# Conditioning columns and gate chunks of a streaming-encoder block moved to other stages

### What does this kernel compute?

```python
ada = c_act @ w_ada + b_ada                 # 9 x 1024 conditioning values from silu(c)
(sh1, sc1, g1, sh2, sc2, g2, sh3, sc3, g3) = jnp.split(ada, 9, axis=-1)
h = modulate(rmsnorm(x), sh1, sc1)
x = x + 0.5 * g1 * swiglu(h, ffn1_w_in, ffn1_w_out)
h = modulate(rmsnorm(x), sh2, sc2)
q_lat, kv_lat, k_pe, ca_q, ca_k, ca_v, gate_a, gate_b = split(h @ w_in)
y_a = mla_attention(q_lat, kv_lat, k_pe) @ w_branch_a
y_b = chunk_attention(ca_q, ca_k, ca_v, rel_bias) @ w_branch_b
x = x + g2 * ((sigmoid(gate_a) * y_a + sigmoid(gate_b) * y_b) @ w_out)
h = modulate(rmsnorm(x), sh3, sc3)
x = x + 0.5 * g3 * swiglu(h, ffn2_w_in, ffn2_w_out)
out = rmsnorm(x)
```

### What does the change do?

Columns 40 to 71 go into tiles 3 to 6 of the first feed-forward, eight a tile, with tile 2's plan for the next tile's norm. Fourteen gate chunks go between the last 28 items of the last tile's chunk attention; the other 50 are spread over the key groups from 24 to the 25th from the end. Gate weights and h2 are loaded ahead of the first key pair, and one store of chunk-attention results ahead of the waits. The first tile pair starts with four steps of tile 0, and its second tile is loaded later. The merge's thA and mA lie where latent probabilities lay, and its first activation waits for the last product. The V halves are copied by one instruction instead of two. Some buffers change place.

```diff
 def norm_plan(f, t):
-    if f == 0 and t == 2:
+    if f == 0 and 2 <= t <= 6:
         return {20: (0,), 21: (1, 2)}, 3, 3
 def after_adds(f, t, m):
-    if f == 0 and t == 2:
+    if f == 0:
         return {6: range(1, 6), 7: (6,)}.get(m, ())
+def ada_of(t):
+    return range(24, 40) if t == 2 else range(8 * t + 16, 8 * t + 24) if 3 <= t <= 6 else range(0)
+def ada_j0(t):
+    return 3 if t == 2 else 11
 def aw(c):
-    if c < 40:
-        return XB[1][:, 1024 * (1 + c % 3):1024 * (2 + c % 3)]
-    return awB[:, c % 2 * 1024:(c % 2 + 1) * 1024]
+    return XB[(ada_tile(c) + 1) % 2][:, 1024 * (1 + c % 3):1024 * (2 + c % 3)]
 def pair_step(s):
-    return s % 4 // 2, s // 4 * 2 + s % 2
+    return (s // 4, s % 4) if s < 8 else (s % 4 // 2, s // 4 * 2 + s % 2)
...
+GATES_1, GATES_1_AT = 14, 12
+def gates_by(x):
+    return 8 * GATES_1 + max(0, (min(x, len(MLA) - 25) + 1 - GATES_AT) * (512 - 8 * GATES_1) // (len(MLA) - 24 - GATES_AT))
+def gate_item(g):
+    return GATES_1_AT + 2 * g + 1
+def gate_bank(g):
+    return PS[5 + g % 3] if g < GATES_1 else PS[2 + g % 2]
...
-                if i == 4:
+                if i == 7:
                     e.dma_start(out=x01[:, :].rearrange("p (k c) -> p k c", c=512), ...
...
+            store_o(NT - 2, 3)
             e.wait_ge(SM["st_pj"], 144 * NT)
...
-            load_pair(0)
+            for u in range(2):
+                e.dma_start(out=WGA[:, 4096 * u:4096 * (u + 1)], in_=wbf[U_WIN + 4 + u]).then_inc(SM["wga_in"], 16)
             for t in range(2):
                 e.dma_start(out=h2[t][:, :], in_=h2D[t]).then_inc(SM["h2_in%d" % t], 16)
-            store_o(NT - 2, 3)
+            load_pair(0)
             for i in range(4):
                 store_o(NT - 1, i)
-            for u in range(2):
-                e.dma_start(out=WGA[:, 4096 * u:4096 * (u + 1)], in_=wbf[U_WIN + 4 + u]).then_inc(SM["wga_in"], 16)
...
 # TensorE, first_part: at each item p of the last tile
+                        elif p >= GATES_1_AT:
+                            gate_steps(min(8 * GATES_1, 4 * (p + 1 - GATES_1_AT)))
 # TensorE, latent_attention: after each key group x
-                    if x >= GATES_AT:
-                        gate_step()
+                    gate_steps(gates_by(x))
 # ScalarE, merge, n == 0
-                    for i in range(4):
-                        e.wait_ge(SM["st_oa%d" % i], 16 * NT)
+                    e.wait_ge(SM["pv_full"], len(MLA))
 # VectorE, halves
-                for hh in range(2):
-                    i = e.tensor_copy(...)   # one half each
+                return e.tensor_copy(...)    # both halves
 # VectorE, gate_copy: unchanged but for the bank, now also after each second item of the last tile
                 if g >= 2:
                     e.wait_ge(SM["st_ga%d" % (g % 2)], 16 * (g // 2))
-                e.tensor_copy(out=gst[g % 2][:, :], in_=PS[2 + g % 2][:, :]).then_inc(SM["ga_set"], 1)
+                e.tensor_copy(out=gst[g % 2][:, :], in_=gate_bank(g)[:, :]).then_inc(SM["ga_set"], 1)
```

More of the change, by code:

```diff
@@ L245, in build_program @@
         sql = at("sql", 3 * 512, BF16, M_ACT + 8192)
-        rec = [at("rec%d" % i, 512, F32, M_ACT + 12288 + 2048 * i) for i in range(2)]
+        rec = [at("rec%d" % i, 512, F32, M_W1 + 77824 + 2048 * i) for i in range(2)]
         rtA = at("rtA", 512, F32, M_ACT + 16384)
@@ L261, in build_program @@
         oAs = at("oAs", 2048, BF16, M_ACT + 16384)
-        cB = at("cB", 1024, F32, M_W2 + 32768)
-        awB = at("awB", 2 * 1024, F32, M_W2 + 36864)
         h2 = [at("h2%d" % b, 4096, BF16, M_X + 16384 + 8192 * b) for b in range(2)]
@@ L271, in build_program @@
         mg = [at("mg%d" % b, 4096, BF16, M_ACT + 8192 * b) for b in range(2)]
-        thA, mA, mB = (at(n, 512, F32, M_ACT + 16384 + 2048 * i) for i, n in enumerate(("thA", "mA", "mB")))
+        thA, mA, mB = (at(n, 512, F32, m) for n, m in (("thA", M_W1 + 79872), ("mA", M_W1 + 77824), ("mB", M_ACT + 20480)))
         thB = at("thB", 512, F32, M_W1 + 86016)
@@ L351, in next_norm, with ada_tile @@
             return f == 0 or t + 1 < NT
-        ADA_J0 = 3
-        ADA_HEAD = 6
+        def ada_of(t):
+            return range(24, 40) if t == 2 else range(8 * t + 16, 8 * t + 24) if 3 <= t <= 6 else range(0)
+        def ada_j0(t):
+            return 3 if t == 2 else 11
+        def ada_tile(c):
+            return 2 if c < 40 else (c - 16) // 8
         def aw(c):
@@ L361, in aw @@
                 return aw0[:, c % 6 * 1024:(c % 6 + 1) * 1024]
-            if c < 40:
-                return XB[1][:, 1024 * (1 + c % 3):1024 * (2 + c % 3)]
-            return awB[:, c % 2 * 1024:(c % 2 + 1) * 1024]
+            return XB[(ada_tile(c) + 1) % 2][:, 1024 * (1 + c % 3):1024 * (2 + c % 3)]
         def aw_slot(c):
-            return c // 2 % 3 if c < 24 else c % 3 if c < 40 else c % 2
+            return c // 2 % 3 if c < 24 else c % 3
         def c_place(c):
-            return c0[:, :] if c < 24 else XB[1][:, 0:1024] if c < 40 else cB[:, :]
+            return c0[:, :] if c < 24 else XB[(ada_tile(c) + 1) % 2][:, 0:1024]
         def pair_step(s):
-            return s % 4 // 2, s // 4 * 2 + s % 2
+            return (s // 4, s % 4) if s < 8 else (s % 4 // 2, s // 4 * 2 + s % 2)
         def row1(m):
@@ L423, in build_program, with gate_group @@
         DONE = (0, 7, 1, 6, 2, 5, 3, 4)
+        GATES_1, GATES_1_AT = 14, 12
         GATES_AT = 24
+        def gates_by(x):
+            return 8 * GATES_1 + max(0, (min(x, len(MLA) - 25) + 1 - GATES_AT) * (512 - 8 * GATES_1) // (len(MLA) - 24 - GATES_AT))
+        def gate_group(g):
+            return next(x for x in range(-1, len(MLA)) if gates_by(x) >= 8 * (g + 1))
+        def gate_item(g):
+            return GATES_1_AT + 2 * g + 1
+        def gate_bank(g):
+            return PS[5 + g % 3] if g < GATES_1 else PS[2 + g % 2]
         def key_groups(t):
@@ L515, in sync_program @@
                         e.wait_ge(SM["out%d" % k], stored(0, t - 1))
+                if ada_of(t):
+                    first = ada_of(t)[0]
                     e.wait_ge(SM["c_out"], 16)
-                    e.dma_start(out=c_place(24), in_=cD.partition_broadcast(128)).then_inc(SM["c_in"], 16)
-                    for c in range(24, 40):
-                        if c >= 27:
+                    e.dma_start(out=c_place(first), in_=cD.partition_broadcast(128)).then_inc(SM["c_in"], 16)
+                    for c in ada_of(t):
+                        if c >= first + 3:
                             e.wait_ge(SM["aw_sum"], c - 2)
                         load_aw(c)
-                    e.wait_ge(SM["aw_sum"], 40)
+                    e.wait_ge(SM["aw_sum"], ada_of(t)[-1] + 1)
                 for k in range(8):
@@ L636, in sync_program @@
                 e.dma_start(out=WGB[:, 4096 * u:4096 * (u + 1)], in_=wbf[U_WIN + 6 + u]).then_inc(SM["wgb_in"], 16)
[L639 to L642, removed]
             def load_ga(t, m):
@@ L667, in sync_program @@
                         else:
-                            e.wait_ge(SM["aw_sum"], 72)
                             load_hb(0)
@@ L682, in sync_program @@
                     e.dma_start(out=oAD[t][:, p * 512:(p + 1) * 512], in_=oAs[:, s * 512:(s + 1) * 512]).then_inc(SM["st_oa%d" % s], 16)
-                    if gt < NT and groups_before(n) >= GATES_AT + 64 * (gt - 1):
+                    if gt < NT and gate_group(8 * (gt - 1) - 1) < groups_before(n):
                         e.wait_ge(SM["ga_full"], 8 * (gt - 1))
@@ L687, in sync_program @@
                         gt += 1
[L688 to L691, removed]
                     if p == 3 and q == 4:
@@ L779, in gpsimd_program, with store_gate @@
             e.memset(vs[:, :], 1.0).then_inc(SM["one_set"], 1)
+            def store_gate(g):
+                e.wait_ge(SM["ga_set"], g + 1)
+                e.dma_start(out=gaD[g // 8][:, (g % 8) * 512:(g % 8 + 1) * 512], in_=gst[g % 2][:, :]).then_inc(SM["st_ga%d" % (g % 2)], 16)
             def square_sum_rows(t, i):
@@ L819, in gpsimd_program @@
                                 rotate_sum(w + 1, name)
+                    else:
+                        for g in range(GATES_1):
+                            if gate_item(g) + 1 == p:
+                                store_gate(g)
             e.wait_ge(SM["cpv_full"], ca0(NT))
@@ L822, in gpsimd_program @@
                 e.dma_start(out=QC[1][hh][96:100, :], in_=maskr[1]).then_inc(SM["qm_in1"], 16)
[L824 to L828, removed]
+            for g in range(sum(gate_item(g) + 1 < 40 for g in range(GATES_1)), 64):
+                if g >= GATES_1 and (g - GATES_1) % 4 == 0 and NMU + NT + (g - GATES_1) // 4 < NU - U_WIN:
+                    cast(NMU + NT + (g - GATES_1) // 4)
+                store_gate(g)
             for i in range(N_CASTS):
@@ L908, in first_pair @@
                     t, j = pair_step(s)
-                    if s % 4 == 0:
-                        e.wait_ge(SM["w1_in%d" % (s // 4)], 16)
```

(64 more changed lines are left out.)

### What did one profiled run look like?

One profiled execution on the slowest core, in us unless ns is written; L12 is line 12 of the kernel. 1 busy time (PEld: TensorE's weight loads), 2 busy tenths in 40 slices (PEclk: granted clock), 3 DMA queues, 4 the chain that ended last, 5 costly groups with the idle time before them and its releaser, 6 DMA issues.

```text
span 3408.5 us, 48048 instructions; the slowest of 8 cores (3393.7 to 3408.5 us)
## 1 busy us (share of the span) xinstructions
PE 3201.6 (94%) x15426; PEld 1468.4 (43%) x15426; DVE 1534.5 (45%) x2082; ACT 1541.7 (45%) x2207; POOL 165.4 (5%) x308
## 2 busy tenths in 40 slices
PE   2999999999998989859999999899999999999998
PEld 0444444444444555424444443344444444444443
DVE  3313433333337776735566554455523333333332
ACT  3112233333335767768788888222323322332231
POOL 0000000000011111100000000000000000000000
PEclk9999999999999999989999999999999999999999
DMA  9744233223254344384646241576541011101100
GB/s 246 124 97 139 96 81 84 58 70 81 75 164 119 85 95 106 80 232 143 177 127 169 70 139 44 191 238 201 157 162 50 10 41 50 50 8 43 50 25 25
DMA packets 152948, 358.16 MB, mean 105 GB/s; under 512 B 33281, under 2 KB 57089, under 8 KB 142466
## 3 DMA queue, kind: packets, MB, share of 16 engines
q1 hardware_dynamic: 139458, 272.76, 25.6%
q0 software_dynamic: 13248, 82.32, 11.3%
HBM read 301.27 MB, written 132.65 MB: 127 GB/s over the span
## 4 chain that ended last, share of the span: by engine, by line
PE 83%; DMA 5%; ACT 4%; DVE 4%; issue 3%; SPq 0%; DVEq 0%; ACTq 0%; POOL 0%; POOLq 0%
PE ps L884 21%; PE pss L899 15%; PE pss L884 10%; PE pss L999 6%; PE pss L1076 5%; PE ps L1091 5%; PE ps L849 5%; PE pss L849 4%; PE ps L919 3%; PE ps L1109 3%; PE pss L936 2%; DMA aw<-adaw 2%; ACT pM L1394 2%; PE pss L919 1%; DVE rA L1721 1%
## 5 line engine op out<-in xcount | busy, mean ns | idle before, releaser
L884 PE MATMUL ps<-hT,w 128*128 128x512 bf16 x3360 | 745.4, 379 | 0.0
L1394 ACT ACTIVATE pM<-pss 128x1024 bf16<-128x1024 f32 x576 | 532.9, 952 | 109.8 <-PE pss L1076 87.8
L899 PE MATMUL pss<-actT,w 128*128 128x512 bf16 x2464 | 536.2, 379 | 0.0
L884 PEld LDWEIGHTS ps<-hT,w 128*128 128x128 bf16 x3360 | 328.8, 98 | 396.4
L899 PEld LDWEIGHTS pss<-actT,w 128*128 128x128 bf16 x2464 | 241.1, 98 | 290.5
L1530 DVE TENSOR_TENSOR actT<-sg,ps 128x512 bf16<-128x512 f32 x210 | 144.3, 688 | 477.3 <-PE ps L884 457.2
L884 PE MATMUL pss<-hT,w 128*128 128x512 bf16 x1568 | 356.1, 380 | 2.6 <-DVE xa L1754 2.6
L1076 PE MATMUL pss<-qc,kc 96*128 96x512 bf16 (+4 forms) x1152 | 326.8, 365 | 28.2 <-DVE oBs L1681 20.7
L1272 ACT ACTIVATE sg<-ps 128x512 f32<-128x512 f32 x210 | 125.4, 597 | 486.0 <-PE ps L884 485.9
L1091 PE MATMUL ps<-pM,vp 128*128 128x512 bf16 (+3 forms) x1152 | 325.2, 363 | 12.6 <-DVE oAs L1727 12.1
L1721 DVE RECIPROCAL rA<-ps 64x512 f32<-64x512 f32 x64 | 214.7, 3354 | 150.5 <-PE ps L1091 149.9
(11 more groups left out here) (154 smaller groups left out, 3345.8 us busy)
## 6 DMA issues: line engine op xcount, KB each, us to landing
wbf<-wsrc POOLq DMA_DIRECT2D x23, 1024.0 KB, 10.4
xa<-x1T SPq DMA_DIRECT2D x88, 256.0 KB, 4.5
awB<-adaw SPq DMA_DIRECT2D x32, 512.0 KB, 4.7
gaD<-gst POOLq DMA_DIRECT2D x64, 256.0 KB, 3.1
gA<-gaD SPq DMA_DIRECT2D x64, 256.0 KB, 4.6
x2T<-xa SPq DMA_DIRECT2D x64, 256.0 KB, 2.6
aw<-adaw SPq DMA_DIRECT2D x12, 1024.0 KB, 17.4
w<-wsrc POOLq DMA_DIRECT2D x11, 1024.0 KB, 19.6
```

Source lines behind the costliest of these rows:

```text
L884: i = e.matmul(ps[:, :], lhsT=W1[:, w0 + k * 256 + 128 * half:w0 + k * 256 + 128 * half + 128], rhs=hTk(k), start=k == 0, stop=k == 7)
L899: i = e.matmul(PS[4 + m % 2][:, :], lhsT=W2[:, m * FF + j * 128:m * FF + (j + 1) * 128], rhs=act(j), start=j == 0, stop=j == JF - 1)
L1394: e.activation(out=pM[x % 3][:, 0:cols], in_=SS[x % 2][:, 0:cols], func=AF.Exp, scale=SCALE_MLA).then_inc(SM["p_set"], 1)
```

### How long did it take before?

| what | value |
|---|---|
| time, median of 3 runs | 3415.92 us (3408.81 to 3602.79) |
| the profiled execution's own time | 3410.09 us |
| span of its slowest core | 3408.5 us (cores 3393.7 to 3408.5) |
| busy TensorE, VectorE, ScalarE | 3201.6, 1534.5, 1541.7 us |
| latent exponentials on ScalarE (L1394) | x576, 952 ns each |
| gate matmuls (L1109) | x512 |
| 32 matmuls of 512 columns back to back, in the chain | 6.91 us |

### What did the forecast say?

TensorE was taken to set the time nearly everywhere, the change acting where it waits or shares work with ScalarE. Terms 18 - 38 - 9 + 8 - 5 = -26 us, from about 3410 to 3384, 8 in 10 between 3358 and 3412.

### Did it help?

New time over old: 1.0025, so close to no change.

The change made the kernel a little slower: the ratio of its runs to those of the kernel before is 1.0025, with a 95% interval of 1.0014 to 1.0037, some 8.5 us of 3410. The lowest of 13 runs each are 3415.09 us after and 3408.31 us before. The forecast was 3384. Executions in which the cores of a die were granted a lower clock and took longer are left out of every comparison; six of the 13 after remain.

A forecast was written before the change was run, and what follows sets the result against it.

The forecast's parts named there:

- The conditioning columns: Latent attention: taking the conditioning sums off VectorE was worth about 10 us, as TensorE idles 7.5 us of 150 with them.
- Entry to latent attention: Last tile's chunk attention up to the first latent scores: these would start near 1518 us, 18 us later.
- the old wait: Entry: last chunk-attention result waits for a store queued behind key loads, first scores at 1500.4 us; issuing it earlier removes this.
- the case for a slower time: Gate stores, two buffers deep, crawl beside key loads and block VectorE: entry 50 us later, latent gain 15, about 3440 us.
- Latent attention: The latent attention stage: 38 us shorter in all, from columns moved, gate matmuls moved and the rest spread.
- The 112 gate matmuls: Latent attention: taking them away saves 24 us of TensorE, until ScalarE's 576 exponentials of 0.95 us (548 us) bind.
- The even spread: Latent attention: spreading the remaining gate chunks removes the matmul-free ends; no size of its own within the 38 us.
- Tiles 3 to 6 of the first feed-forward: First feed-forward: these tiles take tile 2's late norm, plus 8 us for the four tiles.
- The late norm: Tiles 3 to 6: taken over from tile 2, whose window has 1.7 us of TensorE idle where tile 3's has none.
- The start and the V copy: Reordered start of the kernel and the single V copy: together minus 5 us.
- The exit from latent attention: Merge's first activation waits for the last product and no longer 14.3 us for the oAD store: minus 9 us.
- The range: Whole kernel: 8 in 10 between 3358 and 3412 us, around 3384.

### Why was the prediction wrong?

**The main cause.** The change was forecast to save 26 us and cost 8.5 (ratio 1.0025), because the 14 gate chunks that it takes off latent attention cost more where they went. They lengthen the stretch between the issue of the last vD store and the first latent scores by 39.2 us and shorten latent attention by only 15.8: with them taken out of the chunk attention (and the first key pair loaded ahead of the gates' inputs) the two stages took 32.4 + 610.5 us, with them 71.6 + 594.7. These lost 23 us eat what issuing the store of chunk-attention results earlier gains (16.3 us, 48.7 to 32.4 without the chunks) and part of the 12 at the merge's start. The conditioning columns were an even trade, 15.3 us lost in tiles 3 to 6 for 17.8 won in latent attention. The late request for the second tile's x adds 6 us on the median core. In all, the stages of the median core come out at +0.7 us where the forecast had -26; the rest of the 8.5 is the slowest core, which stands 13.5 us above the median core after and 7.4 before. In the profiled execution that was the second tile's x, which took 40.7 us to land there and 24.8 on the median core, so that the first feed-forward matmul stood at 90.9 us, against a median of 75.2; what makes the spread in the others was not shown. With the chunks out of the chunk attention, the columns back beside latent attention and x requested early again, the kernel ran at 0.9929 of the kernel before.

**Entry to latent attention (forecast 18 us later, measured 22.9).** That the early store removes the old wait, and that the chunks would stand waiting for h2, was right: the stall is 15.1 us in the trace, and its end came 23 us after the issue of the last vD store, where the forecast had put 27. The step that failed was to price the 28 items after it at 1.4 us each, 39 us: from the first gate matmul to the first scores 49 us passed. The price held only where nothing waited. TensorE after, slowest core: gate matmuls start 1.30 us apart, then it waits for VectorE (start us, us, engine, line, operation, idle time before it and what ended that):

```profile
1513.70 1.03 PE L1079 MATMUL pss<-h,wga 128*128 128x512 bf16 x4
...
1515.00 1.03 PE L1079 MATMUL pss<-h,wga 128*128 128x512 bf16 x4
...
1520.49 0.38 PE L1055 MATMUL ps<-pbC,VEc 128*128 128x128 bf16 x2 [4.24 <-DVE pbC L1692]
```

And VectorE, which stands before a gate copy until the store of an earlier chunk has freed its buffer:

```profile
1518.93 0.69 DVE L1708 COPY gst<-pss 128x512 f32<-128x512 f32 x1 [6.16 <-DMA gaD<-gst]
```

With the chunks' inputs replaced by a buffer already there the entry took 63.5 us, with their stores left out too 45.6, without the chunks 32.4. I had named this wait in the case for a slower time, and left it out of the sum. That the entry came out within 5 us of the forecast is in part luck, as the stall's end was put too late and the items too short. And the forecast never weighed the two halves of this move against each other: 18 us later, although the early store alone is worth 16.3, means that it had priced the chunks at some 34 us here and credited 24 in latent attention.

**Latent attention (forecast 38 us shorter, measured 29.1).** Three terms were mis-sized. The conditioning columns I credited with 10, from the idle share of TensorE in two windows; put back alone beside latent attention they cost 17.8 us (612.5 against 594.7), and 21.3 with no chunk in the chunk attention (631.8 against 610.5). The windows had shown the right place and too little of it. The 112 gate matmuls I credited with 24.2 us at 0.216 us each; they are worth 15.8 to 19.3, as TensorE then waits longer for ScalarE's exponentials (951 ns each after). TensorE's waits for them in the stage, slowest cores, first after and then with the chunks taken out of the chunk attention (us in total, times, longest):

```profile
PE pss L1119 <- ACT pM L1415: 7.7, 21, 1.2
PE ps L1134 <- ACT pM L1415: 6.3, 5, 1.6
...
PE pss L1118 <- ACT pM L1414: 6.0, 17, 1.1
PE ps L1133 <- ACT pM L1414: 1.7, 2, 1.4
```

That is 14.0 us against 7.7, most of what the 24.2 fell short by. The even spread, credited with the rest, some 4 us, gained nothing that can be seen: with columns and all 64 chunks there, evenly spread, the stage took 631.8 us against 623.8 before. That the sum came within 9 us is in part luck: one term was too small, two were too large.

**Tiles 3 to 6 of the first feed-forward (forecast 8 us longer, measured 15.3).** The late norm was right, about 1.8 us a tile, as tile 2 had it. The failing step was to take tile 2 for the whole price. In tile 2 TensorE idles for the late norm alone; in tiles 3 to 6 the columns' weights are requested only once the stores of h2 of the tile before are issued (in tile 3 at 478.6 us, 14.6 us before the first landed, slowest core), and VectorE stands in program order before each sum. The forecast put these loads at nothing. The waits of tile 3 after (us in total, times, longest):

```profile
DVE xa L1504 <- DMA xa<-adaw: 12.0, 3, 11.0
...
PE pss L903 <- DVE actT L1551: 3.4, 1, 3.4
...
PE pss L881 <- DVE sqs L1528: 2.0, 1, 2.0
```

VectorE waits 11.0 us once for a landing; the program gives TensorE three pairs of PSUM banks to run ahead in, and it sees 3.4 us of this, beside the 2.0 of the late norm. Four late norms are some 7 of the 15.3 us; the other 8 are left to the loads. Where the loads landed later still a tile took 137.4 us, on one core of the execution with the chunks taken out of the chunk attention.

**The start and the V copy (forecast 5 us shorter, measured 6.3 longer at the start; the first pair and the projections 1.9 and 0.6 shorter).** The reordered start asks for the second tile's x later, and was put down as a gain without following what this request feeds. ScalarE's program has the second tile's squares ahead of the first tile's shifts, so the request's place sets the first matmul of either tile. On the median core the late request brought the conditioning values 8 us sooner and the second tile 18 us later, and the later of the two sets the start. With the request early again, and nothing else undone, the start went from 75.2 back to 68.9 us.

**The exit from latent attention (forecast 9 us shorter, measured 12.2).** Right: the first activation of the merge, freed from its wait for a store, follows the last product by 1.6 us, where it stood 13.8 behind it.

The range ended at 3412, and the result, some 8.5 us above the kernel before, lies above it; that the time would stay within 2% was right. By stage, the entry missed by 5 us, latent attention by 9, tiles 3 to 6 by 7, the start and the V copy by 9, and the exit by 3 the other way. The misses at the entry, in the tiles and at the start have one thing in common: each was priced from a stretch where the moved work had not yet stood, and left out what it waits for or what waits for it.

### What carries over to other kernels?

Work moved into an idle stretch of one engine brings its inputs, its copies and its stores with it, and an in-order engine passes each of these waits on to the work that was there first: price the whole item from when its inputs can land, with the number of buffers to its store, not the matmuls alone. When a load is moved later, look for the first instruction that needs it in every engine's program order. And where a metric is the slowest of eight cores, read the median core beside it: a wait on a load that varies from core to core costs by its worst case.

### What did the runs show that I had not expected?

A later request made the load of the second tile's x (2 MB) quicker in the median and far less even. Requested at 16 to 18 us it took 30.9 to 34.1 us to land on the eight cores before; requested at 41 to 43 us it took 22.7 to 28.5 on seven cores after and 40.7 on the slowest. In a kernel whose first 14 gate chunks multiplied a buffer already there and stored nothing, with the request late too, it took 22.9 to 59.9, and the first feed-forward matmul stood between 74.1 and 111.1 us on the eight cores. The weights that GpSimd's queue loads (1 MB each, 22.3 us to landing after, by the median) are asked for when the conditioning sums are done, which is while a late x is still in flight. Over the five traced kernels that ask late (the changed one and four variants of it), x took over 30 us on nine of 40 cores, and on all nine the conditioning values were ready by 56.7 us, where the other 31 had them at 55.7 to 61.3. The Trainium skill, "DMA: Bandwidth & Descriptors", section "Queues, rings and completion order", says that each DMA engine goes round between the queues that have work for it; no run here takes the weight loads away, so that they are the reason is not shown.

TensorE's granted clock fell to 0.55 in the 15.4 us stall after and to 0.90 in the stretch behind it; before, it was 0.50 in the 10 us in which TensorE did nothing ahead of latent attention, the lower of its two levels. The Trainium skill, "TensorE: Matmul & The Clock Gate", section "What's actually happening", gives an idle engine the lower level of 1.2 GHz; the trace agrees, 0.50 of full speed. So a stall on this path is also paid for a little after it ends: the first four gate matmuls behind it took 1.87 us at a granted clock of 0.50, four later ones at 1.00 took 1.03.

The saving of the conditioning sums in latent attention, 17.8 to 21.3 us for 32 sums of 1.22 us (39 us in all), is about half of their time, though VectorE is busy for less than two thirds of the stage. Its order, and not its load, is what TensorE seems to wait for, and the sums are not all that stands in that order: VectorE also waits there for the landing of their weights, in the kernel before (us in total, times, longest):

```profile
DVE awB L1484 <- DMA awB<-adaw: 43.2, 7, 8.5
```

Which part of the 17.8 us is the sums and which these waits no run shows.
